# Differential attention: one combining pass by the ratio of the row sums, with the common factor moved into the row normalisation

### Which function is being tuned?

```python
def diff_attention(qa, ka, va, lam, lam_init, subln_w, bias_table):
    ...
    for i in range(S // Q_BLOCK):
        ...
        logits = jnp.where(mask, logits + bias, -jnp.inf)
        p = jax.nn.softmax(logits, axis=-1)
        attn = p[:, :, 0] - lam_val * p[:, :, 1]
        outs.append(jnp.einsum('bhqk,bhkv->bhqv', attn.astype(v.dtype), v[:, :, :kend]))
    o = jnp.concatenate(outs, axis=2).astype(jnp.float32)
    o = o * lax.rsqrt(jnp.mean(jnp.square(o), -1, keepdims=True) + RMS_EPS)
    o = o * subln_w.astype(jnp.float32) * (1.0 - lam_init)
    ...
```

### What was edited?

Before, VectorE combined the maps of a step in four instructions: the reciprocals of both row sums, the second times the factor in lams (minus lambda), a pass that scales the second map, and a pass that scales the first and adds the second. After it, three: the reciprocal of the second sum alone; its product with lams and the first sum, r = lams * s0 / s1; and one pass, map0 + r * map1. What the rows are multiplied with and summed to is then s0 times its former value. The row normalisation divides by the root of the mean square plus EPS, so s0 cancels there if EPS is multiplied by s0 squared: two small instructions on a 128x32 tile make EPS * s0 * s0, and the instruction that made ms/P + EPS adds that tile instead. The counts that TensorE waits for change with the number of instructions.

```diff
@@ -965,13 +965,12 @@
                 if w >= 0:
                     n = P * (w % NT + 1)
                     dve.wait_ge(expA, 2 * w + 2)
-                    v.reciprocal(smA[:, w, :], smA[:, w, :]).then_inc(attnA, 1)
-                    dve.wait_ge(attnA, 4 * w + 1)
-                    v.tensor_scalar(smA[:, w, 1:2], smA[:, w, 1:2], lams[:, 0:1], None, ALU.mult).then_inc(attnA, 1)
-                    dve.wait_ge(attnA, 4 * w + 2)
-                    v.tensor_scalar(L[:, w % 3, 1, 0:n], L[:, w % 3, 1, 0:n], smA[:, w, 1:2], None, ALU.mult).then_inc(attnA, 1)
-                    dve.wait_ge(attnA, 4 * w + 3)
-                    v.scalar_tensor_tensor(L[:, w % 3, 0, 0:n], L[:, w % 3, 0, 0:n], smA[:, w, 0:1], L[:, w % 3, 1, 0:n],
+                    v.reciprocal(smA[:, w, 1:2], smA[:, w, 1:2]).then_inc(attnA, 1)
+                    dve.wait_ge(attnA, 3 * w + 1)
+                    v.scalar_tensor_tensor(smA[:, w, 1:2], smA[:, w, 1:2], lams[:, 0:1], smA[:, w, 0:1], ALU.mult, ALU.mult
+                                           ).then_inc(attnA, 1)
+                    dve.wait_ge(attnA, 3 * w + 2)
+                    v.scalar_tensor_tensor(L[:, w % 3, 0, 0:n], L[:, w % 3, 1, 0:n], smA[:, w, 1:2], L[:, w % 3, 0, 0:n],
                                            ALU.mult, ALU.add).then_inc(attnA, 1)
                 if u in (ADA_AT[3] + 1, ADA_AT[7] + 2):
                     rd = 1 if u == ADA_AT[3] + 1 else 2
@@ -1007,7 +1006,9 @@
                 if u == 4:
 
                     dve.wait_ge(oA, 64)
-                    v.tensor_scalar(msA[:, :], msA[:, :], 1.0 / P, EPS, ALU.mult, ALU.add).then_inc(fin_v, 1)
+                    fin(v.tensor_tensor(smA[:, :, 0], smA[:, :, 0], smA[:, :, 0], ALU.mult))
+                    fin(v.tensor_scalar(smA[:, :, 0], smA[:, :, 0], EPS, None, ALU.mult))
+                    v.scalar_tensor_tensor(msA[:, :], msA[:, :], 1.0 / P, smA[:, :, 0], ALU.mult, ALU.add).then_inc(fin_v, 1)
                 if u == 11:
                     dve.wait_ge(fin_a, 1)
                     fin(v.reciprocal(msA[:, :], msA[:, :]))
@@ -1428,7 +1429,7 @@
                 v = u - 2
                 if 0 <= v < 32:
                     h, i = v // NT, v % NT
-                    pe.wait_ge(attnA, 4 * v + 4)
+                    pe.wait_ge(attnA, 3 * v + 3)
                     for g in range(ngrp(i)):
                         gg = grp0(v) + g
                         if gg >= 2:
```

### What does the profiler show before the change?

How to read it: one execution, slowest core, us unless ns; L and a number is a source line. 1 busy time by engine, 2 the same in 40 slices (tenths; PEclk the granted TensorE clock), 3 DMA queues, 4 the chain that set the end, 5 groups by cost and what they waited for, 6 DMA issues and landing times.

```text
span 1474.6 us, 19390 instructions
## 1 busy us (share of the span) xinstructions
PE 1311.8 (89%) x6536; PEld 1038.5 (70%) x6536; DVE 918.5 (62%) x1396; ACT 681.2 (46%) x1070; POOL 109.4 (7%) x86
## 2 busy tenths in 40 slices
PE   3699999999997888999999962999999999999962
PEld 0478988888884555778878852777777777777730
DVE  5411111110115776666678878899999999999948
ACT  0411111122125766860021011788888888888722
POOL 0000000000000000000000000111111111111055
PEclk9899999999997999999999975999999999999986
DMA  9401022133238651003453275969961656196163
GB/s 348 164 29 58 29 58 57 50 108 100 80 106 316 240 179 58 2 30 101 128 195 115 110 280 200 364 219 394 399 241 56 225 199 249 56 375 231 60 218 138
DMA packets 115054, 241.98 MB, mean 164 GB/s; under 512 B 15876, under 2 KB 45316, under 8 KB 112952
## 3 DMA queue, kind: packets, MB, share of 16 engines
q1 hardware_dynamic: 98408, 195.99, 37.4%
q0 software_dynamic: 6192, 22.55, 4.5%
q10 hardware_dynamic: 10400, 22.71, 4.0%
HBM read 198.16 MB, written 43.06 MB: 164 GB/s over the span
## 4 chain that ended last, share of the span: by engine, by line
PE 81%; DVE 11%; DMA 3%; issue 2%; ACT 2%; ACTq 0%; SPq 0%; DVEq 0%; POOL 0%; POOLq 0%
PE ps L1356 19%; PE ps L1358 19%; PE ps L1357 19%; PE ps L1610 4%; PE ps L1614 3%; PE ps L1611 3%; PE ps L1424 2%; PE ps L1489 2%; PE ps L1449 1%; DMA A<-in_ada_w_dram 1%; DVE hh L1272 1%; PE ps L1600 1%; PE ps L1409 1%; PE ps L1475 1%; PE ps L1329 1%
## 5 line engine op out<-in xcount | busy, mean ns | idle before, releaser
L1253 DVE TENSOR_TENSOR RL<-EXP,RH 128x1024 fp32r<-128x1024 f32 x312 | 367.6, 1219 | 10.2 <-ACT RH L814 7.9
L814 ACT CAST RH<-EXP 128x1024 fp32r x312 | 325.4, 1051 | 77.6 <-PE ps L1358 38.8
L924 DVE TENSOR_TENSOR WL<-WR,WH 128x2048 fp32r<-128x2048 f32 x21 | 48.1, 2291 | 241.3 <-ACT WH L688 241.3
L1356 PE MATMUL ps<-hTh,WH 128*128 128x512 f32 x480 | 187.9, 392 | 6.5 <-ACT hraw L696 6.5
L1357 PE MATMUL ps<-hTh,WL 128*128 128x512 f32 x480 | 187.6, 391 | 0.0
L1358 PE MATMUL ps<-hTl,WH 128*128 128x512 f32 x480 | 187.5, 391 | 0.0
L1356 PE MATMUL ps<-RH,xTh 128*128 128x512 f32 x416 | 163.0, 392 | 4.1 <-DVE RL L1253 4.1
L1358 PE MATMUL ps<-RL,xTh 128*128 128x512 f32 x416 | 162.8, 391 | 0.0
L1357 PE MATMUL ps<-RH,xTl 128*128 128x512 f32 x416 | 162.7, 391 | 0.0
L1356 PEld LDWEIGHTS ps<-hTh,WH 128*128 128x128 f32 x480 | 90.7, 189 | 25.5 <-ACT hraw L696 6.7
L1357 PEld LDWEIGHTS ps<-hTh,WL 128*128 128x128 f32 x480 | 90.7, 189 | 18.9
(11 more groups left out here) (293 smaller groups left out, 2224.5 us busy)
## 6 DMA issues: line engine op xcount, KB each, us to landing
EXP<-in_exp_w_dram SPq DMA_DIRECT2D x45, 2048.0 KB, 11.5
A<-in_ada_w_dram SPq DMA_DIRECT2D x8, 2048.0 KB, 10.1
WR<-in_w_in_dram SPq DMA_DIRECT2D x15, 1024.0 KB, 5.7
expert_rows<-ysb ACTq DMA_DIRECT2D x26, 512.0 KB, 4.5
gates<-gst ACTq DMA_DIRECT2D x32, 256.0 KB, 2.0
A<-in_ada_w_dram SPq DMA_DIRECT2D x8, 1024.0 KB, 10.6
expert_rows<-zero1k SPq DMA_DIRECT2D x4, 2048.0 KB, 18.6
gin<-gates SPq DMA_DIRECT2D x32, 256.0 KB, 2.9
```

What stands on the lines that cost most here:

```text
L814: nc.scalar.copy(RH[ch % 4][:, :], EXP[:, bass.ds(off + ch * 1024, 1024)]).then_inc(chunk_hi, 1)
L924: v.tensor_tensor(WL[ci % 2][:, :], WR[ci % 2][:, :], WH[ci % 2][:, :].bitcast(F32), ALU.subtract).then_inc(w_lo, 1)
L1253: v.tensor_tensor(RL[ch % 4][:, :], EXP[:, bass.ds(off + ch * 1024, 1024)], RH[ch % 4][:, :].bitcast(F32), ALU.subtract).then_inc(chunk_lo, 1)
L1356: mm(out_, lh, rh, start=first, stop=False)
```

### How long did it take before?

| | |
|---|---|
| median of three runs | 1476.11 us |
| the profiled execution's own time | 1476.72 us |
| its span | 1474.6 us |
| TensorE matmul busy | 1311.8 us (89%) |
| VectorE busy | 918.5 us (62%) |
| ScalarE busy | 681.2 us (46%) |
| granted TensorE clock, whole span | 0.955 |

### What did the forecast say?

Neither TensorE nor VectorE was taken to bound every step of differential attention; TensorE's stream bounds the work from there on. Terms -6.6 + 1 - 0.5 + 0.2 = -5.9 us gave 1470.2 us, range 1466.0 to 1474.5 us.

### Did it help?

About level: a run takes 0.31% less time than it did.

The changed kernel takes 1472.36 us (median of 7 runs, 1470.06 to 1474.98 us), against 1476.11 us for the kernel before (median of 7, 1474.79 to 1478.56 us). The ratio is 0.9969 with a 95% interval of 0.9958 to 0.9979: 4.6 us less (0.0031 of 1476, with 3.1 to 6.2 us as the interval), and clear of zero; the two medians as they stand are 3.75 us apart. The profiled execution took 1472.2 us with a span of 1470.1 us, 4.5 us under that of before.

A forecast was written before the change was run, and what follows sets the result against it.

The forecast's parts named there:

- The direction: Whole kernel: faster by over 0.2% at chance 0.78, within 0.2% at 0.18, slower by over 0.2% at 0.04.
- the way the gain comes about: Differential attention: without the 16.6 us scaling pass each step's combination ends about 0.5 us sooner, shortening waits between VectorE and TensorE.
- the term for the path that takes over: Differential attention: the new chain runs through TensorE in some steps that ran through VectorE, taking 1 us off the gain.
- most of the saving would become idle time: Differential attention: only 6.6 of 16.6 us counts; the rest lengthens VectorE's idle time before scores, 22.8 us in all.
- the share of the removed line in the chain of waits: Differential attention: 4.9% of 134 us, or 6.6 us, lies on the removed line and is saved.
- the removed gaps: Differential attention: gaps before the removed instructions, about 1.1 us in all, give back about 0.5 us on the chain.
- The two tiny instructions in the sliding-window stage: Sliding-window stage: two more VectorE instructions of about 0.2 us each, with a wait after each, charged 0.2 us in all.
- all the rest is bound by TensorE's stream: From the sliding-window stage to the end: TensorE's stream bounds the work, so the shorter stage carries through.
- The tiny product in its new form: Differential attention, each step's combination: the tiny product of another form takes the same 214 ns.
- The other side: the clock: Later microseconds: denser work draws a lower clock, 6 us of matmuls paid back twice, 1479 us; slower by over 0.2% 0.04.

### Why was the prediction right, and which term was mis-sized?

The forecast was 1470.2 us, 5.9 us less, in a range of 1466.0 to 1474.5 us. Measured were 1472.36 us and a ratio of 0.9969, 4.6 us less (3.1 to 6.2 us). The direction and the way the gain comes about were right; the term for the path that takes over was too small by more than a microsecond.

**The main cause.** The gain comes from the full-width scaling pass that VectorE no longer makes in each of the 32 steps of differential attention. Of its 16.6 us the stage became about 4.5 us shorter. With the pass alone put back, the rest of the change kept, the kernel was as slow as before (ratio 1.0005, 0.9992 to 1.0018).

**That most of the saving would become idle time: right.** The prediction let only 6.6 of the 16.6 us count and put the rest where VectorE waits for scores. These waits grew from 22.8 to 31.5 us in the stage, and with the pass put back they were 23.1 us. The reason is a loop. TensorE writes the scores of a step only after both maps of the step before are reduced (bias added and row minimum taken, by VectorE), and VectorE reduces only what is written, so a middle step is scores plus reduction; the combination of the two maps, also VectorE's, runs while TensorE writes. The kernel before, in a step of 768 keys (start, duration, engine, line; L1424 writes scores, L972 is the pass that the change removes, L974 the combining pass, L962 the reduction; VectorE's tiny instructions left out):
```profile
530.66 1.56 PE L1424 MATMUL ps<-Ka,Qa 64*128 64x512 f32 x8 [0.74 <-DVE nmA L962]
530.97 0.49 DVE L972 TENSOR_SCALAR L<-L,smA 128x512 f32<-128x512 f32 x1
531.49 0.75 DVE L974 SCALAR_TENSOR_TENSOR L<-L,smA 128x512 f32<-128x512 f32 x1
532.25 0.96 DVE L962 CUSTOM_DVE_ANT_0 L<-ps,biasA 128x768 f32<-128x768 f32 x1
```
The combination ended at 532.24 us and the scores at 532.22 us: VectorE went straight on. After the change:
```profile
528.03 1.56 PE L1425 MATMUL ps<-Ka,Qa 64*128 64x512 f32 x8 [0.74 <-DVE nmA L962]
528.34 0.75 DVE L973 SCALAR_TENSOR_TENSOR L<-L,smA 128x512 f32<-128x512 f32 x1
529.62 0.96 DVE L962 CUSTOM_DVE_ANT_0 L<-ps,biasA 128x768 f32<-128x768 f32 x1 [0.53 <-PE ps L1425]
```
The combination ends at 529.09 us, the reduction starts 1.59 us after the scores began, as before, and the 0.53 us in brackets is what was saved and lost. The step is 3.49 us long in both, and still 3.49 us with the combining pass left out as well.

**Where the rest was gained.** At the turn of a head the scores become short (128 keys) while the combinations of 896 and 1024 keys are still due, and TensorE has to wait for them before it can transpose. At the turn from the second head to the third, before and after:
```profile
512.00 0.69 DVE L972 TENSOR_SCALAR L<-L,smA 128x896 f32<-128x896 f32 x1
512.72 1.15 DVE L974 SCALAR_TENSOR_TENSOR L<-L,smA 128x896 f32<-128x896 f32 x1
513.92 0.98 PE L1437 MATMUL ps<-ident,L 128*128 128x128 f32 x7 [1.74 <-DVE L L974]
```
```profile
510.09 1.15 DVE L973 SCALAR_TENSOR_TENSOR L<-L,smA 128x896 f32<-128x896 f32 x1
511.30 0.98 PE L1438 MATMUL ps<-ident,L 128*128 128x128 f32 x7 [1.03 <-DVE L L973]
```
TensorE's wait fell from 1.74 to 1.03 us, about the 0.69 us of the removed pass. Putting the pass back only in the last two steps of each head (8 instructions, 5.8 us of VectorE) brought back 1.8 of the 2.4 us that steps 8 to 31 (of 32, numbered from 0) had gained at full clock; putting it back in the other six (24 instructions, 10.9 us) brought back 0.45 us. In the first eight steps of the stage it was the other way: there the run with the pass in the first six steps of a head took 30.83 us and the one with it in the last two 30.19 us, against 31.33 us with all passes and 30.01 us with none. Why these steps differ wasn't tried.

**The term that was mis-sized.** The forecast took the share of the removed line in the chain of waits (followed back from the last instruction, at each step to what released it), 6.6 us, and allowed 1 us for the new chain that would take its place. It had to be 2.1 us for the 4.5 us that the stage gained (6.6 - 4.5), or 2.6 us if the removed gaps gave the 0.5 us that was counted for them. In a step that combines 640 keys the chain held 0.56 us of the pass:
```profile
534.46 0.56 DVE L L972
535.05 0.90 DVE L L974
535.99 0.77 PE ps L1437 x5
536.76 0.89 PE ps L1449 x8
537.65 1.85 PE ps L1329 x16
```
and the same stretch after the change is scores:
```profile
531.52 1.77 PE ps L1425 x8
533.29 0.69 PE ps L1438 x5
533.99 0.89 PE ps L1450 x8
534.88 1.85 PE ps L1330 x16
```
From the start of the scores (534.15 and 531.52 us in the timelines) to the adaLN product behind these pieces it was 3.50 us before and 3.36 us after (537.65 - 534.15, 534.88 - 531.52). So 0.14 us were gained where the chain had shown 0.56 us. The pass in a step of 512 and one of 384 keys stood in the chain with 0.50 and 0.43 us, and putting it back in all steps of at most 512 keys cost 0.3 us over the last 23 steps. The path over TensorE's own scores was only that much shorter than the one over VectorE, and the chain shows only the longer one.

**The small terms.** The removed gaps between instructions, counted with 0.5 us, can't be told from the pass, as they went with it. The two tiny instructions in the sliding-window stage took 0.19 and 0.18 us; from the first sliding-window scores to the transposes of the normalised rows it was 67.2 us before and 67.4 us after. That is the 0.2 us charged, but whether these instructions cause it wasn't tried: they end at 587.1 us and the square root behind them has its table loaded only at 594.8 us, so the square root isn't held up by them. That all the rest is bound by TensorE's stream was not quite so: right behind the sliding-window stage the chain of waits ran for some 15 us over VectorE (653.3 to 668.0 us in the kernel before). The shorter stage carried through all the same. The tiny product in its new form took 220 ns, against 214 ns assumed.

**The other side: the clock.** The rival was that denser work would draw a lower clock later and give 1479 us, a figure that its own terms (6 us paid back twice) don't yield. It did not come: the clock was 0.93 in the stage after the change and 0.92 before it, 0.955 to 0.957 over the whole span in the seven runs of the changed kernel and 0.953 to 0.957 in twenty later runs of the kernel before, and behind the transposes of the normalised rows the gain only shrank from 4.9 to 4.5 us up to the end. The clock did blur the reading: the profiled executions had none, one or two places in the stage where it sank to a mean of 0.79 over 8 us; one such place cost 1.5 us in the kernel before. Of the 5.1 us that the stage lost between the two profiles, 4.5 us are put down to the change and some 0.6 us to the different place and cost of these stretches, by the reading of the steps.

**The pass that went was the cheap one.** At 1024 columns the removed one-tensor pass took 753 ns, and the two-tensor pass that stays takes 1284 ns. The Trainium skill, "VectorE: DVE Perf Modes", section "The perf-mode tier table", has `tensor_scalar` on fp32 data in SBUF at twice the rate of `tensor_tensor`. The trace agrees in kind, with a factor of 1.7 (1284 to 753 ns) against another two-tensor operation. So the ratio form saves less of VectorE's time than the other pass would have been worth.

### What carries over to other kernels?

Before taking the share of a line in the chain of waits as its worth, look at what would be waited for in its place: in the step of 768 keys above the scores ended 0.02 us before the combination, so removing 0.49 us bought almost nothing. In a loop in which two engines hand a buffer back and forth, work beside the loop is exposed mainly where the loop is short, here at the turn of each head. If the loop itself is the bound, what could help is a second score buffer or a shorter reduction; neither was tried here.

### What did the runs show of the hardware?

In these kernels a scalar operand that is a constant was cheaper on VectorE than one that is a column in SBUF. The combining pass over 1024 columns took 1284 ns with the column, and 1226 ns with the constant 1.0; the tiny multiplication of a 128x1 tile took 214 ns and 153 ns. In the run with the pass put back (the two forms of 1024 columns):
```profile
L975 DVE SCALAR_TENSOR_TENSOR L<-L 128x1024 f32<-128x1024 f32 x4 | 4.9, 1226 | 0.1
L973 DVE TENSOR_SCALAR L<-L,smA 128x1024 f32<-128x1024 f32 x4 | 3.0, 754 | 0.1
```
58 ns in each of 32 steps is 1.9 us of VectorE's time, enough to hold the 0.8 us by which that run's stage was shorter than before; that it is the cause wasn't tried.

The stage begins at half clock. TensorE had next to nothing to do from 452 to 456 us in the kernel before, and the granted clock was 0.50, the lower level of 1.2 GHz, there and until about 465 us:
```profile
444.00:448.00 4.00, 3.49 (x16) 2.56 (x14) 0.00 (x0) 0.48 (x1) 0.00 (x0) 1.00 0.06 22
448.00:452.00 4.00, 2.21 (x12) 0.93 (x12) 1.29 (x8) 0.12 (x1) 0.00 (x0) 0.96 0.84 240
452.00:456.00 4.00, 0.03 (x2) 0.00 (x0) 1.02 (x5) 3.14 (x9) 0.00 (x0) 0.50 1.08 322
```
The Trainium skill, "TensorE: Matmul & The Clock Gate", section "What's actually happening", says that an idle array is gated to 1.2 GHz, and the trace agrees. How soon the full clock returned differed: the mean from 448 to 464 us was 0.61 before and 0.58 after the change, but 0.68 in the run with one more tiny instruction of VectorE in each step and in the one with the pass put back in the steps of at most 512 keys. These two also had no later place at lower clock. So their first eight steps took 27.7 us instead of the 30.0 us of the changed kernel although they did more work: with the tiny instruction more, the third step took 3.03 us for 4.17 us, as the full clock came sooner, and the fifth to seventh together 12.74 us for 14.16 us, as the later place was missing.

The same shows between runs of one kernel. With the tiny instruction more the granted clock over the whole span was 0.962 in the run of 1470.76 us, the profiled one, and 0.951 in the run of 1480.84 us. With the pass put back in the steps of at most 512 keys it was 0.958 to 0.959 in all five runs, against 0.953 to 0.957 in the twenty runs of the kernel before beside them. This can explain how a kernel with more work came out with a ratio of 0.9956: differences of some 2 us are read here from the steps at full clock and not from the whole time. What decides where the clock sinks stays open.
